# DRAM layout of three large weight matrices: one contiguous block for each load

**Profiler page.** The page is one execution under the profiler, slowest core; times in us unless marked ns, Lnnn a source line. Parts: engine busy times, 40 slices in busy tenths (PEclk is TensorE's granted clock), DMA queues, the critical chain, the costliest instruction groups (busy, mean ns, idle before and its releaser), DMA issues.

```text
span 1351.8 us, 25641 instructions; the slowest of 8 cores (1331.4 to 1351.8 us)
## 1 busy us (share of the span) xinstructions
PE 1233.9 (91%) x8992; PEld 660.3 (49%) x9136; DVE 859.7 (64%) x1530; ACT 702.9 (52%) x1324; POOL 649.6 (48%) x745
## 2 busy tenths in 40 slices
PE   4889989999979989999999999999999999998997
PEld 2545545555534434544455556555554444554443
DVE  2567666767669218834676677676776823883377
ACT  3656656766722427732256677676662334773300
POOL 2267656555631535575015755655652063658400
PEclk9989989999999989999999999999999999999999
DMA  8476667565564890079736768857655598006711
GB/s 195 59 131 144 140 119 139 112 149 123 109 168 106 131 157 5 0 112 172 169 81 140 139 135 169 157 109 143 118 132 160 100 146 132 1 1 97 122 63 70
DMA packets 121962, 157.43 MB, mean 116 GB/s; under 512 B 66288, under 2 KB 92912, under 8 KB 121840
## 3 DMA queue, kind: packets, MB, share of 16 engines
q0 software_dynamic: 41072, 78.80, 37.3%
q1 hardware_dynamic: 80768, 76.98, 21.3%
HBM read 192.73 MB, written 27.00 MB: 163 GB/s over the span
## 4 chain that ended last, share of the span: by engine, by line
PE 59%; DVE 13%; ACT 8%; DMA 8%; issue 7%; POOL 4%; another core or an unknown queue 0%; SPq 0%; DVEq 0%; POOLq 0%; ACTq 0%
PE PS L298 59%; DMA WH<-wuz 4%; ACT L676 3%; DVE ARENA L999 2%; ACT ARENA L749 2%; DVE ARENA L1022 2%; ACT ARENA L717 2%; POOL ARENA L1438 2%; DVE ARENA L994 1%; DMA ARENA<-xp 1%; DVE ARENA L1002 1%; DVE ARENA L1020 1%; DMA ARENA<-ARENA 1%; DVE ARENA L1084 1%; DMA WH<-wia 1%
## 5 line engine op out<-in xcount | busy, mean ns | idle before, releaser
L298 PE MATMUL PS<-XT,WH 128*128 128x512 bf16 x2491 | 587.2, 384 | 25.5 <-DMA WH<-wuz 10.8
L298 PEld LDWEIGHTS PS<-XT,WH 128*128 128x128 bf16 x2560 | 239.7, 99 | 297.2 <-issue 45.7
L298 PE MATMUL PS<-WBIG,OT 128*128 128x512 bf16 x1000 | 225.5, 380 | 1.7 <-issue 0.5
L298 PE MATMUL PS<-ARENA 128*128 128x128 bf16 (+4 forms) x1360 | 119.9, 208 | 50.6 <-DVE ARENA L1084 24.7
L1394 POOL TENSOR_TENSOR ARENA<-ARENA 128x4 f32<-128x4 f32 x64 | 60.3, 942 | 209.9 <-DVE ARENA L1002 209.8
L298 PEld LDWEIGHTS PS<-WBIG,OT 128*128 128x128 bf16 x1024 | 98.9, 98 | 118.4 <-issue 3.6
L1126 DVE SCALAR_TENSOR_TENSOR ARENA<-ARENA,PS 128x512 f32<-128x512 f32 (+1 forms) x80 | 46.6, 591 | 151.0 <-ACT ARENA L801 151.0
L676 ACT ACT_TABLE_LOAD x108 | 138.6, 1283 | 2.9 <-PEq L135 1.1
L298 PEld LDWEIGHTS PS<-ARENA 128*128 128x128 bf16 (+2 forms) x1360 | 75.5, 100 | 126.4 <-issue 114.1
L298 PE MATMUL PS<-WH,XT 128*128 128x128 bf16 x2048 | 129.7, 219 | 0.8
L298 PEld LDWEIGHTS PS<-WH,XT 128*128 128x128 bf16 x2048 | 118.6, 98 | 2.7
(11 more groups left out here) (159 smaller groups left out, 1834.6 us busy)
## 6 DMA issues: line engine op xcount, KB each, us to landing
WH<-wia POOLq DMA_DIRECT2D x64, 512.0 KB, 9.0
ARENA<-s SPq DMA_DIRECT2D x32, 512.0 KB, 6.9
sso<-ARENA SPq DMA_DIRECT2D x32, 512.0 KB, 8.7
WH<-wuz POOLq DMA_DIRECT2D x32, 512.0 KB, 11.7
ARENA<-xp SPq DMA_DIRECT2D x24, 512.0 KB, 4.5
WBIG<-woa POOLq DMA_DIRECT2D x16, 512.0 KB, 7.5
WBIG<-wv POOLq DMA_DIRECT2D x16, 512.0 KB, 16.5
WBIG<-wob POOLq DMA_DIRECT2D x16, 512.0 KB, 15.4
```

Source lines behind the costliest of these rows:

```text
L298: return pe.matmul(out, lhsT=lhsT, rhs=rhs, start=start, stop=stop, skip_group_check=True)
```

**Old kernel.**

| | us |
|---|---|
| median of 3 runs | 1357.47 (1352.60 to 1361.69) |
| the profiled execution | 1352.83 |
| its span on its slowest core | 1351.8 (all cores: 1331.4 to 1351.8) |
| PE busy | 1233.9 (91%) |
| DVE busy | 859.7 (64%) |
| ACT busy | 702.9 (52%) |
| POOL busy | 649.6 (48%) |

**Reference program.**

```python
def hgrn2_branch(x, s0, w_in, lb, gnorm, w_out):
    proj = x @ w_in                                   # (B, L, 4*2048)
    q, f_logit, i_in, gate = jnp.split(proj, 4, axis=-1)
    ...
    o, s_new = hgrn2_recurrence(q, log_f, v, s0)      # 16 heads, chunks of 64
    ...                                               # norm per head, times silu(gate)
    return o @ w_out, s_new                           # w_out_a: 2048 x 1024

def chunk_gmlp_branch(x, w_in, lnv_g, lnv_b, w_s, b_s, w_out):
    proj = x @ w_in                                   # (B, L, 3*2048)
    u, v = jnp.split(jax.nn.gelu(proj[..., :4096]), 2, axis=-1)
    z = proj[..., 4096:]
    v = layer_norm(v, lnv_g, lnv_b)
    mixed = einsum('gts,bnsgc->bntgc', tril(w_s), chunks(v)) + b_s
    return (u * mixed * jax.nn.silu(z)) @ w_out, v    # w_out_b: 2048 x 1024

x = layer_norm(ALPHA * x + branch(x))                 # for both layers
```

**Modification.** Each of the three matrices is stored as eight blocks of 128 x 2048, in the order in which one load takes its elements, and the load takes `src[k]` whole. The elements, the place that each has in WBIG, the number of loads and their order stay.

```diff
-    woa = din("woa", [128, 16 * 1024])
+    woa = din("woa", [8, 128, 2048])
     wuz = din("wuz", [16, 128, 8 * 256])
-    wv = din("wv", [128, 8 * 2048])
-    wob = din("wob", [128, 16 * 1024])
+    wv = din("wv", [8, 128, 2048])
+    wob = din("wob", [8, 128, 2048])
...
             def load_big(src, k):
-                if src is wv:
-                    part = src[:, :].rearrange("p (k c) -> p k c", c=2048)[:, (k % 2) * 4:(k % 2) * 4 + 4, (k // 2) * 512:(k // 2 + 1) * 512]
-                else:
-                    part = src[:, :].rearrange("p (e f) -> p e f", f=1024)[:, (k % 4) * 4:(k % 4) * 4 + 4, (k // 4) * 512:(k // 4 + 1) * 512]
-                g.dma_start(out=cut(WBIG[:, k, :], 512), in_=part).then_inc(S["d_wb", k], 16)
+                g.dma_start(out=cut(WBIG[:, k, :], 512), in_=cut(src[k], 512)).then_inc(S["d_wb", k], 16)
...
-    woa = c(np.asarray(w_out_a, f)[0].reshape(16, 128, 1024).transpose(1, 0, 2).reshape(128, 16 * 1024))
+    woa = c(np.asarray(w_out_a, f)[0].reshape(4, 4, 128, 2, 512).transpose(3, 0, 2, 1, 4).reshape(8, 128, 2048))
...
-    wv = c(wb[:, 2048:4096].reshape(8, 128, 2048).transpose(1, 0, 2).reshape(128, 8 * 2048))
-    wob = c(np.asarray(w_out_b, f)[0].reshape(16, 128, 1024).transpose(1, 0, 2).reshape(128, 16 * 1024))
+    wv = c(wb[:, 2048:4096].reshape(2, 4, 128, 4, 512).transpose(3, 0, 2, 1, 4).reshape(8, 128, 2048))
+    wob = c(np.asarray(w_out_b, f)[0].reshape(4, 4, 128, 2, 512).transpose(3, 0, 2, 1, 4).reshape(8, 128, 2048))
```

**Estimate beforehand.** TensorE, busy in 91% of the span, was taken as the bound. Three wuz waits give 5 to 6 us, issue 1 us at most; with some lost, 1357.5 - 5 = 1352.5 us, range 1341 to 1361.

**After the run.** New time over old: 0.993, so faster.

The kernel takes 1346.12 us as the median of 7 runs, beside 1356.25 us for the kernel before in 7 runs; the ratio is 0.993, with a 95% interval of 0.9903 to 0.9957. The profiled execution took 1344.13 us and its span is 1343.1 us on the slowest core (1327.8 to 1343.1 on the eight), 8.7 us less than the span of the kernel before.

The account below looks back on a forecast made before the run.

Parts of the forecast that it names:

- The direction and the place: No TensorE wait ends on a WBIG load; wuz loads queued behind them end three waits, 10.8 us in all.
- The count of packets: On the software queue, one packet per contiguous run: 41,072 packets fall to about 22,640, with the bytes unchanged.
- narrowness is not what sets the time of a load; bytes are: Read from a narrow woa load landing in 7.5 us and a contiguous wia load of the same size in 9.0 us.
- a tenth off a crowded load at most, about 2 us: Expected upper limit of what one-piece rows save on a WBIG load in a crowded queue.
- The sum over three waits: Two us from each of three TensorE waits on wuz, one of them shorter than that, give 5 to 6 us.
- The term for the first wait: About 2 us off the longest TensorE wait on a wuz load, 6.7 us.
- The 5 us that were kept: Some gain is lost to waits on other things right behind, so 5 us is taken off 1357.5 us.
- The time of issue: GpSimd saves 0.2 us on each of 48 loads, 10 us, nearly all slack; 1 us at most on the path.
- The strongest way to the other side: Larger packets hold up key-row transposes beside the woa loads; 0.5 us for each of 16 loads would give 1365.5 us.

**Why the time fell by 0.7%, and where the prediction was right and wrong.**

**The main cause.** It is where the pieces of a wv load lie in DRAM. The kernel before takes from each row of wv four pieces of 2 KB that lie exactly 8 KB apart, in rows 64 KB apart, and in the stretch where these loads are issued they land late. With the rows only padded, so that the pieces lay 10 KB and the rows 80 KB apart, still scattered and still 41,072 packets, the median landing of a wv load went from 16.5 to 12.5 us and the kernel to 0.9954 of its time (0.9934 to 0.9974). With wv alone made contiguous it was 0.9956; with all three matrices, 0.993 and, measured again, 0.9927. The wuz blocks (the u and z weights of layer 1) stand among the wv blocks on one queue, so in the first pass TensorE waited 1.15 us for one of them where it had waited 6.66 us. Behind the long wait it ran at a granted clock of 0.53, behind the short one at 1.00: the 96 matmuls behind the wait took 20.88 us in place of 23.21 us. These are 5.5 and 2.3 us of the 8.7 us by which the span fell.

**The direction and the place: right.** The prediction said that no wait ends on the re-laid matrices themselves, that the blocks of wuz behind them in GpSimd's queue are what TensorE waits for, and that this is where the gain must come from. It forecast 1352.5 us, 5 us less than before, in a range of 1341 to 1361. The kernel took 1346.12 us: in the range, faster as forecast, and with about double the forecast gain.

**The count of packets: right, and worth nothing that was measured.** The software queue was to go from 41,072 to about 22,640 packets, and it has 22,640. With each block contiguous in DRAM but read in narrow pieces, so that all 41,072 packets were back, the kernel still ran at 0.9942 (0.9923 to 0.9961). Of the three effects of the change, packets, time of issue and place in DRAM, the prediction priced the first two, which can be read in the profile, and not the third. The Trainium skill, page "DMA: Bandwidth & Descriptors", section "Why small descriptors are slow (HBM only)", puts the fixed cost of a packet at about 3 cycles beside a packet's length in 32-byte beats. By that, as an estimate from the page, 2 KB pieces have little to save, and the run with the packets put back agrees.

**The step that failed: "narrowness is not what sets the time of a load; bytes are", and from it "a tenth off a crowded load at most, about 2 us".** Narrowness does not set it, as the run with the packets put back shows. But bytes alone do not either: the same bytes in the same narrow pieces landed in 16.5 us, and in 12.5 us once the rows were padded. The step was read from one comparison, a woa load with 7.5 us beside a wia load with 9.0 us, and woa is a poor witness for wv: its pieces lie 4 KB apart, not 8, and it is loaded in a stretch where its loads land in 7.5 us. Nor is a wia load one block in DRAM: its 8 KB pieces lie 16 KB apart. Changing woa alone gave 0.9999. The page of the kernel before had the row that was needed, wv with 16.5 us, and the prediction did not use it. In the crowded stretch (440 to 470 us, slowest core) a wv load went from 20.1 to 15.3 us and the wuz loads among them from 20.4 to 15.8 us: not 2 us but 4.6 to 4.8 us. The layout had been treated as a matter of the size of the pieces; where they lie was never looked at, though it stands in the old slice (`c=2048` floats, 8 KB).

**The sum over three waits: wrong in its parts.** It took about 2 us from each of the three waits of TensorE on wuz (6.66, 1.82 and 2.34 us). One wait gave all: the stretch from the first output product of layer 0 to the first v product shrank by 8.9 us, and all that comes after took 842.1 us before and 842.8 us after. The term for the first wait was mis-sized (5.5 us, not 2), and one term was missing: the clock, 2.3 us on top of that wait. In the second pass the wait of 1.82 us is gone and that of 2.34 us is one of 2.68 us, and the part got no shorter; why the first of them gave nothing was not followed further. That the total came out within the range owes something to luck: two of the three terms gave nothing, and the first, with its clock, gave nearly four times its share. The 5 us that were kept are right in sign and half of what was measured.

**The time of issue: right as far as can be told.** A wv load was issued in 803 ns and now is in 591 ns. The prediction gave that 1 us at most on the path; with 0.2 us of work put ahead of each of the 48 loads the kernel ran at 0.9936 beside 0.9927, and the two intervals lie almost on each other.

**The strongest way to the other side: it did not happen.** Larger packets were to hold up the transposes of the key rows in layer 0. Those transposes land in 2.4 us as the median in both kernels, and the first output product starts at 364.8 us where it started at 365.4 us.

**What stays open.** The padding changed two distances together, that of the pieces (8 to 10 KB) and that of the rows (64 to 80 KB), and they were not tried apart. A large distance of the pieces is not slow by itself: with narrow pieces in a contiguous block the four pieces of a row lay 256 KB apart, with neighbouring rows 2 KB apart, and wv landed in 13.2 us. What sets the slow layout apart from the three fast ones is that all the 2 KB pieces of a load begin a whole number of 8 KB from each other, so that a load touches only one 2 KB piece in four; that this is the reason is argued from the addresses and not shown, and what in the memory makes it slow was not measured. The padded matrix is also 2 MB larger, so matrices behind it may lie elsewhere; but the contiguous wv, of the old size, gained the same. wv is loaded only in crowded stretches, so whether its old layout is slow in a quiet one is not known either. wob, with its pieces 4 KB apart, landed in 15.4 us before and in 14.5 us after; whether it adds the rest between 0.9956 and 0.9927 was not tried alone.

**What to carry to other kernels.**

When a layout in DRAM changes, look at where the pieces that one load takes lie, not only at their length: here pieces 8 KB apart in rows 64 KB apart cost about 0.45% of the kernel's time, and the extra packets nothing that could be measured; padding the rows by a quarter cured it as well as a new layout did. Price a faster load by the loads queued behind it, in the stretch where the queue is full, and not by the landing of a similar load in a quiet stretch. And where TensorE waits, look at the granted clock behind the wait and count the slow matmuls with it: here 2.3 us behind 6.66 us, but nothing behind one of 3.34 us.

**What the runs showed of the hardware.**

- Loads of 1 MB of f32 (cast to 512 KB of bf16) in 2 KB pieces 8 KB apart, in rows 64 KB apart, landed in 20.1 us in the crowded stretch (440 to 470 us), and in 15.3 us when contiguous. The same scattered 2 KB pieces 10 KB apart, in rows 80 KB apart, landed in 12.5 us as the median of the kernel, where the old distances gave 16.5 us. The Trainium skill, page "DMA: Bandwidth & Descriptors", section "Latency and other measured facts", has a slowdown for copies whose rows lie 2 MiB, or 4 and 8 MiB, apart, and names padding by a few KiB or a contiguous layout as its cure. The runs here agree with the cure, with both kinds (0.9954 and 0.9956), and show a slowdown at far smaller distances; that the two have one cause is not shown.
- Four times as many packets (512 in place of 128 for a load, 2 KB read in each in place of 8 KB) made no difference that the times could tell (0.9942 beside 0.9927, intervals overlapping).
- GpSimd issues a load of 512 packets in about 803 ns and one of 128 in 591 ns: 212 ns for 384 packets, 0.55 ns each.
- Behind a wait of 6.66 us TensorE's granted clock was 0.53 for the next matmuls, and behind one of 1.15 us it was 1.00. The length alone did not decide: the 16 matmuls behind a wait of 3.34 us took 3.61 us, those behind one of 2.68 us took 5.02 us at a granted clock of 0.59 for the first 3.5 us.
